# A one-core hybrid decoder step: finer waits in four stages, sums moved between products, two weight units fetched a stage early

## What was changed

In `stage_tail`, the sums of the squares run between the odd products of the next third; the last third's products are split after block 6; residuals, squares and sums of the end norm are interleaved by halves. `f0`'s last block also fetches the first two units of `w_vc` into `y`, and `stage_project` for `vc` does not fetch them. In attention, TensorE's cached turns wait for `c_exped` before the transposes and for `c_sums` before the last small product; the cached products wait for the fifth link of `c_dv`, and the weight column comes behind them. In GLA the wait for the masks moves to their first use. In GLA for samples the key and query exponentials come first.

```diff
 stage_project(..., weights_there=False)
+            if weights_there:
+                for u in range(2):
+                    sp.sem_inc(landed[u], 16)
-            if fetched is None:
+            elif fetched is None:
 stage_tail, sync
+            if w_then is not None:
+                for dst, unit in w_then:
+                    sp.dma_start(dst, unit).then_inc(then_landed, 16)
+                sp.wait_ge(then_landed, 16 * len(w_then))
 stage_tail, tensor
-            for n in range(NT):
-                end_sum(n)
+            odd(0, range(KB))
+            odd(1, range(KB))
+            end_sum(0)
+            odd(2, range(SPLIT))          # SPLIT = 6
+            end_sum(1)
+            odd(2, range(SPLIT, KB))
+            end_sum(2)
             if w_next is not None:
                 pre_sum(e, 0)
-                pre_sum(e, 1)
                 for q in range(FIRST * NT):
...
-                    if q == FIRST - 1:
-                        pre_sum(e, 2)
+                    if q in (FIRST - 2, 2 * FIRST - 2):
+                        pre_sum(e, n + 1)
 stage_tail, scalar
             end_squares(0)
+            end_root(0)
             end_squares(1)
-            end_root(0)
+            end_root(1)
             end_squares(2)
-            end_root(1)
...
             round_unit(NEXT + 2)
             square(e, 0)
             end_root(2)
-            square(e, 1)
             pre_root(0)
+            square_half(e, 1, 0)
             shift(e, 0)
+            square_rest(e, 1)
             pre_root(1)
-            square(e, 2)
+            square_half(e, 2, 0)
             shift(e, 1)
             for q in range(FIRST):
                 next_first(q)
+            square_rest(e, 2)
             pre_root(2)
 stage_tail, vector
+            for u in range(SPLIT):
+                add_odd(2, u)
+            residual(e, 0, hs=(0,))
+            for u in range(SPLIT, KB):
+                add_odd(2, u)
+            residual(e, 0, hs=(1,))
             if w_next is None:
-                for n in range(NT):
-                    residual(e, n)
+                residual(e, 1)
+                residual(e, 2)
                 return
-            residual(e, 0, NEXT + 2)
-            residual(e, 1)
+            rest_unit(NEXT + 2)
+            residual(e, 1, hs=(0,))
             normalise(e, 0)
             low_part(e, 0)
-            residual(e, 2)
+            residual(e, 1, hs=(1,))
+            residual(e, 2, hs=(0,))
             normalise(e, 1)
             low_part(e, 1)
+            residual(e, 2, hs=(1,))
             normalise(e, 2)
             low_part(e, 2)
 stage_attention, tensor, cached_turns
-                pe.wait_ge(c_sums, i * SEQS + (r + 1))
+                pe.wait_ge(c_exped, i * SEQS + (r + 2))
...
+                pe.wait_ge(c_sums, i * SEQS + (r + 1))
                 nc.tensor.matmul(bank_b[0:1, S_ROW], cs[:], ...)
 stage_attention, tensor, cached_products
-                pe.wait_ge(c_weighted, i * SEQS + (r + 1))
-                nc.tensor.matmul(bank_a[:, W_COL], wrow[:], ...)
+                pe.wait_ge(c_dv, i * (SEQS * C_LINKS) + (r * C_LINKS + 5))
...
+                pe.wait_ge(c_weighted, i * SEQS + (r + 1))
+                nc.tensor.matmul(bank_a[:, W_COL], wrow[:], ...)
 stage_gla, vector
-            dve.wait_ge(lv_in, 16)
...
                     dve.wait_ge(topped, (c + 1) * TOP)
+                    if c == 0:
+                        dve.wait_ge(lv_in, 16)
 stage_gla_samples, scalar
-            act.wait_ge(dv, at["sub"])
-            for e in [ek, *E]:
+            nc.scalar.activation(eq[:], bt, ACT.Exp, scale=IT)
+            act.wait_ge(dv, at["last"])
+            nc.scalar.activation(ek[:], ek[:], ACT.Exp, scale=IT).then_inc(exped, 1)
+            act.wait_ge(dv, at["sub"])
+            for e in E:
                 nc.scalar.activation(e[:], e[:], ACT.Exp, scale=IT)
```

More of the change, by code:

```diff
@@ L593, in stage_project @@
 def stage_project(nc, g, tag, spare, w, rotated, plain, dst, w_ada=None, ada_first=0, ada_parts=(),
-                  fetched=None, before_dst=None):
+                  fetched=None, before_dst=None, weights_there=False):
     (n_rot, rot_out), (n_plain, plain_out) = rotated, plain
@@ L798, in stage_tail @@
 def stage_tail(nc, g, tag, l, gated, weights, gate, w_out, w, y, x_in, x_mid, x_out, conv_in, conv_out, room,
-               w_next=None, keep=None):
+               w_next=None, keep=None, w_then=None):
     PAIRS = FB // 2
@@ L811, in stage_tail @@
     A_ADDS = 2 * (FIRST - 1) + KB - FIRST
+    SPLIT = 6
     with ExitStack() as stack:
@@ L861, in stage_tail @@
                  [xe[0], xe[1], xe[0]], x_out)
+        then_landed = k.sem("then_landed")
         n_done, n_taken, n_stored, silued = (k.sem(x) for x in ("n_done", "n_taken", "n_stored", "silued"))
@@ L1119, in _, with odd @@
             pe.wait_ge(lod, FB)
-            for n in range(NT):
-                for u in range(KB):
+            def odd(n, us):
+                for u in us:
                     at = n * KB + u
@@ L1238, in mid_root, with square_half, square_rest @@
                 reciprocal_root(m, j, free, free_at, m.summed, j + 1)
+            def square_half(nm, n, h):
+                act.wait_ge(nm.x_made, 2 * n + h + 1)
+                if nm.spec_pre is not None:
+                    nc.scalar.activation(half(nm.x[n], h), half(third(y, n), h), ACT.Square).then_inc(nm.x_squared, 1)
             def square(nm, n):
[L1241 to L1244, removed]
+                square_half(nm, n, 0)
+                square_rest(nm, n)
+            def square_rest(nm, n):
+                square_half(nm, n, 1)
                 act.dma_start(nm.x_out[:, :, n * TT:(n + 1) * TT], third(y, n)).then_inc(nm.x_stored[n], 16)
@@ L1502, in add_third, with residual @@
                 add_squares(A_TAKES + u + 1, A_ADDS + u, sqt, sq[u % 2][:, 0:TT])
-            def residual(nm, n, between=None):
+            def residual(nm, n, between=None, hs=(0, 1)):
                 pc_, ys = prompt_cols(n), third(y, n)
@@ L1508, in residual @@
                 dve.wait_ge(nm.rooted, j + 1)
-                for h in range(2):
+                for h in hs:
                     yh = half(ys, h)
@@ L1714, in _ @@
                 rest_unit(NEXT)
[L1715 to L1719, removed]
+            for u in range(KB):
+                add_odd(0, u)
+            if w_next is not None:
+                rest_unit(NEXT + 1)
+            for u in range(KB):
+                add_odd(1, u)
+            for u in range(SPLIT):
[4 more added lines that the diff above has]
+            residual(e, 0, hs=(1,))
             if w_next is None:
-                for n in range(NT):
-                    residual(e, n)
+                residual(e, 1)
+                residual(e, 2)
                 return
-            residual(e, 0, NEXT + 2)
-            residual(e, 1)
+            rest_unit(NEXT + 2)
+            residual(e, 1, hs=(0,))
             normalise(e, 0)
             low_part(e, 0)
-            residual(e, 2)
+            residual(e, 1, hs=(1,))
+            residual(e, 2, hs=(0,))
             normalise(e, 1)
             low_part(e, 1)
+            residual(e, 2, hs=(1,))
             normalise(e, 2)
@@ L2074, in stage_attention @@
         block = stack.enter_context(nc.Block())
+        C_LINKS = 8
         W_COL, PICK = slice(0, 1), 16
@@ L2197, in cached_products @@
                 pe.wait_ge(c_pready, i * SEQS + (r + 1))
-                pe.wait_ge(c_weighted, i * SEQS + (r + 1))
-                nc.tensor.matmul(bank_a[:, W_COL], wrow[:].rearrange("o g r -> o (g r)"), g.ones[0:1, 0:1],
-                                 start=True, stop=True)
+                pe.wait_ge(c_dv, i * (SEQS * C_LINKS) + (r * C_LINKS + 5))
                 pe.wait_ge(vn_in, i * (SEQS * 16) + (r + 1) * 16)
@@ L2207, in cached_products @@
                                          vt[n][:, j, :], start=(j == 0), stop=(j == GP - 1 and n < G - 1))
+                pe.wait_ge(c_weighted, i * SEQS + (r + 1))
+                nc.tensor.matmul(bank_a[:, W_COL], wrow[:].rearrange("o g r -> o (g r)"), g.ones[0:1, 0:1],
+                                 start=True, stop=True)
                 n = G - 1
@@ L2270, in mix @@
                 nc.vector.scalar_tensor_tensor(out=mine, in0=p2[:, 0:L], scalar=rs[:, 1:2], in1=mine, op0=ALU.mult, op1=ALU.add).then_inc(mixed, 1)
-            C_LINKS = 8
             def cached_chain(i, r, n):
@@ L2961, in _ @@
             chain = Seq(dve, dv)
+            for h in range(H):
+                bh = bt[:, h, :].rearrange("p (b t) -> p b t", t=NS)
+                last = nc.vector.tensor_tensor(ek[:, h, :].rearrange("p (b t) -> p b t", t=NS),
+                                               bc(bh[:, :, NS - 1:NS], [P, NB, NS]), bh, ALU.subtract)
+            chain.link(last)
+            at["last"] = chain.n
             for l, i in enumerate(LV):
@@ L2966, in _ @@
```

(18 more changed lines are left out.)

## What the kernel has to compute

```python
for l in range(DEPTH):                               # DEPTH = 2, D_MODEL = 1024
    hp = _modulate(xp, g_pre_mix[l], mp[0], mp[1])   # RMSNorm, scale, shift; the same for hs
    if l % 2 == 0:    # retention and differential attention; samples attend to a paged cache of 2048
        yp, sp, kp_new, vp_new = _ab_mixer(hp, ...)
    else:             # gated linear attention (GLA), in chunks
        yp, sp = _gla_mixer(hp, s0, w_in_c[o], w_gate_c[o], b_gate_c[o], g_gla[o], w_out_c[o])
    xp = _residual(xp, yp, g_post_mix[l], mp[2])     # x + gate * RMSNorm(y)
    hp = _modulate(xp, g_pre_ffn[l], mp[3], mp[4])
    fp, cbp = _conv_ffn(hp, buf_p, w_up[l], conv_w[l], conv_b[l], w_down[l])
    xp = _residual(xp, fp, g_post_ffn[l], mp[5])
```

## Where the time went without the edit

| | before |
|---|---|
| time, median of 3 runs (lowest to highest) | 3232.51 us (3229.04 to 3234.13) |
| the profiled execution's own time / its span | 3233.39 us / 3231.5 us |
| PE busy (share of the span) | 2977.9 us (92%) |
| DVE / ACT busy | 1485.2 us (46%) / 1070.3 us (33%) |
| last odd product of the down projection started, `f0` / `f1` | 1681.07 us / 3194.61 us |

### One profiled run, no edit

How to read it: one execution, slowest core, us unless ns; L and a number is a source line. 1 busy time by engine, 2 the same in 40 slices (tenths; PEclk the granted TensorE clock), 3 DMA queues, 4 the chain that set the end, 5 groups by cost and what they waited for, 6 DMA issues and landing times. The chain is left out here.

```text
span 3231.5 us, 50504 instructions
## 1 busy us (share of the span) xinstructions
PE 2977.9 (92%) x19632; PEld 2739.9 (85%) x19632; DVE 1485.2 (46%) x2311; ACT 1070.3 (33%) x1988; POOL 92.8 (3%) x128
## 2 busy tenths in 40 slices
PE   6999977897999999999998989588799999999996
PEld 4899953445999999999987989376699999999996
DVE  4243035565564544444466100465565544444546
ACT  4111113346453323333334111343544233333232
POOL 0000000000000000000000000251000000000000
PEclk9999987898999999999999999898899999999998
DMA  5333177772321111111123211333531111111113
GB/s 231 125 125 128 44 290 252 278 267 78 124 81 47 39 45 52 45 39 52 39 73 132 73 64 44 137 131 112 174 117 51 46 52 43 41 52 39 45 46 112
DMA packets 144554, 320.40 MB, mean 99 GB/s; under 512 B 12481, under 2 KB 77858, under 8 KB 136114
## 3 DMA queue, kind: packets, MB, share of 16 engines
q1 hardware_dynamic: 103730, 249.68, 22.1%
q10 hardware_dynamic: 40704, 69.09, 6.0%
HBM read 273.08 MB, written 45.64 MB: 99 GB/s over the span
## 5 line engine op out<-in xcount | busy, mean ns | idle before, releaser
L250 PE MATMUL f_acc<-h_hi,f_hi 128*128 128x352 f32 x1632 | 537.3, 329 | 14.7 <-issue 6.6
L250 PE MATMUL f_acc<-h_hi,f_lo 128*128 128x352 f32 x1632 | 532.2, 326 | 0.0
L250 PE MATMUL f_acc<-h_lo,f_hi 128*128 128x352 f32 x1632 | 529.1, 324 | 0.0
L250 PE MATMUL f_acc<-m_hi,f_hi 128*128 128x352 f32 x1248 | 410.4, 329 | 8.0 <-DVE m_lo L1481 3.7
L250 PE MATMUL f_acc<-m_hi,f_lo 128*128 128x352 f32 x1248 | 406.5, 326 | 0.0
L250 PE MATMUL f_acc<-m_lo,f_hi 128*128 128x352 f32 x1248 | 404.1, 324 | 0.0
L250 PE MATMUL f_acc<-f_ghi,f_hi 128*128 128x352 f32 x1056 | 342.8, 325 | 7.3 <-DVE y L1658 6.8
L250 PE MATMUL f_acc<-f_glo,f_hi 128*128 128x352 f32 x1056 | 340.1, 322 | 0.0
L250 PE MATMUL f_acc<-f_ghi,f_lo 128*128 128x352 f32 x1056 | 339.6, 322 | 0.0
L250 PEld LDWEIGHTS f_acc<-h_hi,f_hi 128*128 128x128 f32 x1632 | 310.9, 190 | 17.8 <-issue 11.4
L1651 DVE TENSOR_TENSOR y<-y,f_acc 128x1056 f32<-128x1056 f32 x160 | 200.2, 1251 | 263.9 <-PE f_acc L250 263.9
(11 more groups left out here) (366 smaller groups left out, 4984.8 us busy)
## 6 DMA issues: line engine op xcount, KB each, us to landing
f_st<-w_ffn SPq DMA_DIRECT2D x132, 512.0 KB, 3.4
kt<-cache_k SPq DMA_DIRECT2D x128, 256.0 KB, 5.0
vt<-cache_v SPq DMA_DIRECT2D x64, 256.0 KB, 5.7
att_vt<-cache_v SPq DMA_DIRECT2D x64, 256.0 KB, 6.4
gla_ada_w<-w_ada SPq DMA_DIRECT2D x14, 1024.0 KB, 7.0
x<-y ACTq DMA_DIRECT2D x9, 1408.0 KB, 6.0
ret_ada_w<-w_ada ACTq DMA_DIRECT2D x12, 1024.0 KB, 7.8
y<-w_qkv SPq DMA_DIRECT2D x10, 1024.0 KB, 6.1
```

The lines of the kernel that those rows point to most:

```text
L250: last = nc.tensor.matmul(out, a(kk), b(kk), start=(n == 0), stop=(n == 3 * nk - 1))
```

## On the chip

New time over old: 1.0036, so close to no change.

The changed kernel is slower: 3244.11 us, median of 8 runs (3236.15 to 3248.06), beside 3231.24 us for 8 runs of the kernel before (3228.21 to 3235.55). The ratio on record is 1.0036, 95% interval 1.0026 to 1.0046; the two medians divided give 1.0040. The profiled execution took 3247.84 us, with a span of 3245.9 us, and is one of the longer of the eight.

What follows compares the result with a forecast made beforehand. PE is busy for 92% of the span and no products are removed, so only its idle time at stage borders and the tail can be won. Terms 5 + 3 + 5 + 1.5 + 1.5 + 4 = 20 us give 3212.5 us, range 3204 to 3221.

Steps and rivals of the forecast that it cites:

- The first tail: End of the first tail: next projection's first product earlier, third third's low part later with PE waiting; net 3 us won.
- strongest way to the other side: First tail's later third norm costs 15 us more than its early start gives, attention gains nothing: 3235 us; slower, 0.03.
- about 9 us later relative to that start: First tail: third norm's sum behind the second third's second piece delays the third third's low part about 9 us.
- by about 11 us: First tail: the next projection's first product, at 1718.09 before, comes forward by about 11 us.
- The second tail: Before the first residual: VectorE's 7.25 us idle goes, less one group of sums and two adds; 5 us won.
- about 2 us: Second tail: one group of sums delays the first residual, after block 6 of the last third, by about 2 us.
- The value projection: PE's 11.36 us wait there: ScalarE's 5.91 us fetch wait goes under products, rounding and remainder stay; 5 us won.
- GLA and samples: GLA: VectorE's 3.04 us mask wait, 1.5 us won; samples: transposes behind a 7.70 us wait start about 1.5 us earlier.
- Attention: PE's waits for weight row (7.6 us) and sums (5.6 us) mostly go, but the prompt's chain sets pace too: 4 us.

## Afterwards

### Why the prediction was wrong

The prediction was 3212.5 us, 20 us faster; the kernel became 12.9 us slower. The main cause is the order of the next layer's norm at the end of the first tail: its sums over the second and third third's squares stand on TensorE behind pieces of the next projection, which are themselves late. With that order alone put back, and everything else as changed, the time fell from 3244.11 to 3225.44 us, which is under the kernel before.

**The first tail, +3 us forecast, -21.9 us measured in the traces.** The step had the right mechanism for the third third: its sum stands on TensorE behind the second third's second piece, so its low part comes late and TensorE waits. The prediction even named this as its strongest way to the other side (15 us lost, 3235 us) and gave a slower kernel a chance of 0.03. Both of its sizes failed (they give 2 us net where the text has 3), and one delay had no term.
- It put the third third's low part "about 9 us later relative to that start". Measured, it was ready 50.5 us after the first third's first product; before, 31.1 us after, so it became 19.4 us later. What was put at nothing is the second third: its own sum now stands behind the first third's second piece, its products start 24.6 us after the first third's instead of 20.2, and only then does the ring for the third third begin. One turn of it took 25.9 us: 10.0 for two pieces, 4.9 for the sum, 11.0 for the root, the normalisation and the low part. From the first product to the value projection this cost 21.2 of the 21.9 us, the gain at the border left aside: 11.3 us more waiting (5.55 and 7.15 us, against 1.39 before), 4.9 us for the second third's sum, which stood ahead of the first product before, and 5.0 us in which the same products took longer (TensorE busy for 204.2 us instead of 194.3, the sum included). After each wait the products ran at the lower clock first; the two stretches behind the waits were granted 0.80 and 0.82 of full speed, 1.00 before.
- It brought the next projection's first product forward "by about 11 us". It came at 1718.77 us instead of 1718.09. Two groups of sums now stand ahead of the last product, and the fetch of a weight unit that waits for that product went out 9.5 us later; ScalarE rounds that unit ahead of the first third's squares and waited 4.66 us for it. Behind this wait the first third's sums took 7.70 us at a granted clock of 0.64, and 4.97 us at 1.00 with the end norm's sums put back behind the products. With these put back the early start came out (29.5 us from the sums to the first product, 36.6 us before), and the kernel still took 3237.42 us, because the later thirds waited as long.

**The second tail, 5 us forecast, 0.6 us measured.** The 7.25 us of idle VectorE did go, but one group of sums was taken at "about 2 us" and lasts 4.89 us. VectorE stood idle for 4.69 us in front of the last third's first add instead, for 1.05 us in front of its seventh block, and for 0.87 us in front of a later residual, until its input had landed; 0.64 us of the 7.25 are left.

```profile
3211.44 2.94 DVE L1687 TENSOR_TENSOR y<-y,f_acc 128x352 f32<-128x352 f32 x6 [4.69 <-PE f_acc L250]
...
3219.07 1.00 DVE L1687 TENSOR_TENSOR y<-y,f_acc 128x352 f32<-128x352 f32 x2 [1.05 <-PE f_acc L250]
...
3226.57 1.63 DVE L1543 TENSOR_TENSOR y<-y,room 128x1408 f32<-128x1408 f32 x1 [0.87 <-DMA room<-x]
```

The size could have been read before the change: the 48 matmul records of the sums, two for each sum, took 14.36 us in the trace of the kernel before, which is 4.8 us for each third. The Trainium skill, FP8 and Floating Point Precision, section TensorE Precision Notes, says that a true float32 product takes 4 passes through the array. The traces agree: one sum of 352 columns takes 0.61 us (4.89 by 8), one product of rounded parts about 0.16 us.

**The value projection, 5 us forecast, 4.5 us measured** (TensorE's wait 11.36 to 6.88 us): right, rounding and remainder stayed, and the projection behind the border took 1.1 us less.

**GLA and samples, 3 us forecast, about 1.3 us measured** from the value projection's last product to the second tail's first up product. (For the samples VectorE's subtraction for the keys was moved ahead too, which the diff does not list.)

**Attention, 4 us forecast, no difference measured.** With attention's waits alone changed the kernel took 3231.21 us beside 3230.40 us. Inside the stage the size was about right: TensorE's waits for the weight row and the sums fell from 13.2 to 1.2 us in that kernel's trace, its wait for the fetch of a sample's keys grew from 3.3 to 9.5 us and 5.0 us of waiting for ScalarE came new, and behind the keys it was idle for 20.4 us instead of 24.0. The step that failed is that such a gain arrives at the end. Of the 7 us by which the last scores came earlier in the traces, 3.9 us were left by the first down product of the first tail with attention alone changed, and nothing with the whole change. The cause stays open: the end of attention was granted a lower clock in these two traces (0.80 and 0.71, 1.00 before; 16.8 and 17.9 us instead of 13.9), but took 13.9 us as before in two others that have the same waits.

With all of the tail's order put back, early fetch and the rest as changed, the kernel took 3222.47 us: some 8 us of the 12 that the forecast had for those parts (value projection 5, GLA and samples 3, attention 4) are real.

### What to carry to other kernels

A sum placed on an in-order engine between products of another third delays not one consumer but a ring: sum, root, normalisation, low part, products, and then the next sum. Before moving it, follow the ring once round for every third, with the duration of the sum read from the trace, and look at which fetches wait for a product that it moves. The same holds for a wait that is taken away: look at what the engine will wait for next. In attention, what was won ahead of the fetch of the keys went into a longer wait for it. What the splitting of the residuals into halves is worth by itself was not tried.

### What the runs showed of the hardware that was not expected

TensorE's clock in the same stretch differed from trace to trace. The same 1300 products of attention, behind the wait for the keys, kept TensorE busy for 181.1 us (granted 0.90) with attention's waits alone changed, for 186.0 us (0.87) before, and for up to 189.1 us in a trace of the same waits. The products that end attention took 13.9 us in three of the six traces (granted 1.00 in that of the kernel before) and 16.8 to 17.9 us in the other three (0.80 and 0.71 in two of them), with 3.6 us idle in each. With attention alone changed the executions fell into two groups, 3221.91 to 3229.12 us and 3233.30 to 3234.74 us, that go with the mean clock of the whole run (0.957 to 0.961 and 0.954 to 0.956). What decides between them no run here shows.

After each of TensorE's three longest waits at the first tail's end (9.47, 5.55 and 7.15 us) its products started 0.29 us apart instead of 0.16, and the first 4.6 us or more were granted 0.50 of full speed, which is 1.2 instead of 2.4 GHz. The Trainium skill, TensorE: Matmul & The Clock Gate, section "HAM oscillation — how this bites in real kernels", describes waits for DMA between groups of products that lower the clock again each time; the changed kernel's three thirds, each begun at the lower clock, agree with it, though two of the three waits here were for VectorE.
